# Scores of both maps of a row together, with second passes over 64 contraction rows

**Trace summary.** How to read it: one execution, slowest core, us unless ns; L and a number is a source line. 1 busy time by engine, 2 the same in 40 slices (tenths; PEclk the granted TensorE clock), 3 DMA queues, 4 the chain that set the end, 5 groups by cost and what they waited for, 6 DMA issues and landing times. The chain is left out here.

```text
span 1849.7 us, 25976 instructions
## 1 busy us (share of the span) xinstructions
PE 1816.2 (98%) x9034; PEld 1530.4 (83%) x9034; DVE 1249.0 (68%) x2347; ACT 883.8 (48%) x1686; POOL 372.5 (20%) x351
## 2 busy tenths in 40 slices
PE   6999999999999999999999999999999999999998
PEld 4888888888888888888888888887888888888886
DVE  5467666667667775777656776787766876776676
ACT  5555655667666766643324211353333232344444
POOL 2246332111111111134220000012322323200011
PEclk9999999999999999999999999999999999999999
DMA  7533333122231232244336571135656566469522
GB/s 238 147 98 103 91 94 83 38 81 59 81 91 47 58 92 103 103 131 137 107 124 206 156 240 50 46 148 168 214 178 206 196 233 239 137 245 405 195 89 91
DMA packets 191161, 256.47 MB, mean 139 GB/s; under 512 B 9812, under 2 KB 132820, under 8 KB 187592
## 3 DMA queue, kind: packets, MB, share of 16 engines
q1 hardware_dynamic: 188968, 254.99, 42.0%
q10 hardware_dynamic: 2080, 0.04, 0.1%
HBM read 176.28 MB, written 71.63 MB: 134 GB/s over the span
## 5 line engine op out<-in xcount | busy, mean ns | idle before, releaser
L216 PE MATMUL ps<-h_hi,w_hi 128*128 128x512 f32 x888 | 362.1, 408 | 4.2 <-PEq L627 1.8
L218 PE MATMUL ps<-h_hi,w_lo 128*128 128x512 f32 x888 | 347.7, 392 | 0.0
L217 PE MATMUL ps<-h_lo,w_hi 128*128 128x512 f32 x888 | 347.3, 391 | 0.0
L819 POOL TENSOR_TENSOR w_lo<-w_raw,w_hi 128x256 fp32r<-128x256 f32 x148 | 109.4, 771 | 511.4 <-ACT w_hi L876 511.4
L216 PEld LDWEIGHTS ps<-h_hi,w_hi 128*128 128x128 f32 x888 | 167.6, 189 | 36.9 <-issue 2.8
L218 PEld LDWEIGHTS ps<-h_hi,w_lo 128*128 128x128 f32 x888 | 167.1, 188 | 37.0
L217 PEld LDWEIGHTS ps<-h_lo,w_hi 128*128 128x128 f32 x888 | 167.8, 189 | 29.2
L1044 DVE CUSTOM_DVE_ANT_0 probs_bc<-ps,bias 128x640 f32<-128x640 f32 (+7 forms) x128 | 90.6, 708 | 76.6 <-PE ps L1200 31.4
L2184 POOL TENSOR_TENSOR bias<-w_raw 128x512 f32<-128x512 f32 x20 | 29.0, 1448 | 516.3 <-DMA w_raw<-in_w_gate_up 504.7
L216 PE MATMUL ps<-down_ring_w,down_ring_a 128*128 128x512 f32 x308 | 119.8, 389 | 0.0
L217 PE MATMUL ps<-down_ring_w,down_ring_a 128*128 128x512 f32 x308 | 119.8, 389 | 0.0
(11 more groups left out here) (350 smaller groups left out, 4471.2 us busy)
## 6 DMA issues: line engine op xcount, KB each, us to landing
w_raw<-in_w_in SPq DMA_DIRECT2D x50, 512.0 KB, 5.0
w_raw<-in_w_gate_up SPq DMA_DIRECT2D x44, 512.0 KB, 3.8
k_stack<-k_stack SPq DMA_DIRECT2D x24, 512.0 KB, 5.5
gate_in<-gates_scratch SPq DMA_DIRECT2D x24, 512.0 KB, 3.7
down_rows<-in_w_down SPq DMA_DIRECT2D x11, 1024.0 KB, 7.1
hidden_scratch<-hidden_stage SPq DMA_DIRECT2D x22, 512.0 KB, 4.7
weight_sums_scratch<-weight_sums SPq DMA_DIRECT2D x11, 1024.0 KB, 4.9
gates_scratch<-gate_sigmoid SPq DMA_DIRECT2D x21, 512.0 KB, 2.9
```

The lines of the kernel that those rows point to most:

```text
L216: nc.tensor.matmul(out, w_hi, x_hi, start=first, stop=False)
L217: nc.tensor.matmul(out, w_hi, x_lo, start=False, stop=False)
L218: return nc.tensor.matmul(out, w_lo, x_hi, start=False, stop=last)
L819: last = nc.gpsimd.tensor_tensor(w_lo[part], w_raw[part], w_hi[part].bitcast(F32), ALU.subtract)
```

**Old kernel.**

| what | value |
|---|---|
| median of 3 runs | 1852.16 us (1851.07 to 1852.24) |
| the profiled execution: its time, its span | 1851.62 us, 1849.7 us |
| TensorE busy, matmul | 1816.2 us (98%) |
| VectorE, ScalarE, GpSimd busy | 1249.0 us (68%), 883.8 us (48%), 372.5 us (20%) |
| from 125 to 179 us: TensorE, VectorE, ScalarE busy | 52.33, 36.51, 30.26 us of 54 |
| from 179 to 233 us: the same | 53.10, 34.73, 32.23 us of 54 |
| granted TensorE clock in both | 1.00 |
| TensorE waiting for L1091 (mix), 71 to 285 us | 4.4 us, 6 times, longest 0.9 us |

**Computes.**

```python
def step(args):
    q_blk, i = args                      # 128 queries
    ...
    s = jnp.einsum("bqhmd,bkhmd->bhmqk", q_blk, k).astype(jnp.float32) * scale
    s = jnp.where(allowed, s + bias.astype(jnp.float32)[None, :, None], NEG_INF)
    p = jax.nn.softmax(s, axis=-1)
    a = p[:, :, 0] - lam * p[:, :, 1]
    return jnp.einsum("bhqk,bkhe->bqhe", a.astype(v.dtype), v)
```

**Modification.** A new function `score_maps` issues the scores of both maps of row i together. Per piece it issues a first pass over 128 contraction rows for each map, and then a second pass over 64 rows for each: partitions 0 to 63 for map 0 and 64 to 127 for map 1 (`near`). These hold the high part of q against the low part of k, so the product of the two low parts is no longer computed in these units. Both maps are signalled at once at the end, and the scores of row i wait until both maps of row i - 1 have been read. In the step loop the pair is issued at even steps; before, one map was issued at every step. Units of the other kinds are unchanged.

```diff
+            def score_maps(c, i):
+
+                par, n = c["par"], i + 1
+                s = 2 * i
+                if s == 0:
+                    pe.wait_ge(proj_out, 6 * c["unit"] + 4)
+                    pe.wait_ge(k_shifted, 32 * c["unit"] + 32)
+                if s >= 2:
+                    pe.wait_ge(scores_read, c["step"] + s)
+                if s == STEPS // 2:
+                    pe.wait_ge(proj_out, 6 * c["unit"] + 9)
+                pieces, width = halves_of(n)
+                rows = slice(i * P, (i + 1) * P)
+                for piece in range(pieces):
+                    keys, cols = slice(piece * width, (piece + 1) * width), slice(piece * HALF, piece * HALF + width)
+                    for m in range(2):
+                        nc.tensor.matmul(scores[m][:, cols], q_st[:, par, m, rows], k_st[:, par, 2 * m, keys], start=True, stop=False)
+                    for m in range(2):
+                        near = slice(m * HD, (m + 1) * HD)
+                        last = nc.tensor.matmul(scores[m][:, cols], q_st[near, par, m, rows], k_st[near, par, 2 * m + 1, keys],
+                                                start=False, stop=True)
+                last.then_inc(scores_ready, 2)
...
-                score(b, c, 0)
-                score(b, c, 1)
+                if b == 0:
+                    score_maps(c, 0)
+                else:
+                    score(b, c, 0)
+                    score(b, c, 1)
...
                 for s in range(STEPS + 1):
-                    if s + 2 < STEPS:
+                    if s + 2 < STEPS and b == 0 and s % 2 == 0:
+                        score_maps(c, s // 2 + 1)
+                    elif s + 2 < STEPS and b > 0:
                         score(b, c, s + 2)
                     if s in turns:
                         turn_probs(b, c, s)
```

**Predicted.** It took TensorE to bound the first kind of unit: 2.2 us a unit saved, 2.0 us of switches eating that, 3.2 us of waits, 13 us in four units. It predicted 1865 us, range 1853 to 1874.

**Effect.** The kernel now needs 1.9% more time.

| kernel | median | ratio to before, 95% interval |
|---|---|---|
| before | 1852.28 us (1851.07 to 1852.55, 6 runs) | |
| after | 1887.72 us (1884.9 to 1890.25, 6 runs) | 1.019 (1.018 to 1.020) |

The change makes the kernel 35.4 us slower. The profiled execution of after has a span of 1883.0 us against 1849.7 us, 33.3 us more. It arises in the four units of the first kind. Each unit turns v (TensorE transposes it) with eight passes that the timeline shows as one row; from the first unit's to the fifth's, it took 74.86 to 301.04 us before (226.2 us) and 74.11 to 334.40 us after (260.3 us), 34.1 us more, or 8.5 us a unit.

What follows compares the result with a forecast made beforehand.

Steps and rivals of the forecast that it cites:

- TensorE bounds these units, so every wait is time: First kind of attention unit: TensorE busy 52 to 53 of every 54 us, so each new wait adds time.
- The second passes on different halves overlap: Each row's second passes, 64 rows for either map: expected to overlap, saving at best 2.2 us a unit.
- Going in and out of 64 rows costs 0.17 us a piece, which just eats the saving: Twelve pieces a unit, two switches each at 0.08 to 0.09 us: 2.0 us, eating the saving of 2.2 us.
- The waits add 3.2 us a unit: New TensorE waits on VectorE's reads and mix in each first-kind unit: 3.2 us a unit, 13 us in four.
- The two predicted places: Wait for the mix before TensorE turns, about 0.8 us later; next row's scores awaiting the other map's read, 1.9 us.
- The smaller waits: Rows 5 and 8 of a unit, other waits mostly hidden by projection pieces: 0.5 us together.
- the forecast of 13 us: Added TensorE waits in the four first-kind units, 3.2 us each, taken as the net slowdown.
- its best case: Switches drain little and projection pieces hide the waits: up to 4 x 2.2 us off, 1844 us; faster by over 0.2%: 0.11.

**Why the prediction was right on the direction and wrong on the size.**

Forecast were 1865 us, 1853 to 1874; measured 1887.7 us, against 1852.3 us before. The main cause is the coupling of the two maps: scores of a row are issued only when both maps of the row before have been read, and are handed over only when both are done. So TensorE, which bounds these units, stands still twice a unit for 1.4 and 1.65 us, and its clock drops at these waits. With the coupling alone, and full second passes, the kernel took 1878.1 us, 25 of the 35 us. The 64-row passes add 8 to 10 us to it: 1887.7 against 1878.1 us, or 1877.5 against 1869.6 us where both kernels had their waits filled and the clock was full.

A unit is one head; its eight rows of queries make 12 pieces of up to 512 key columns.

Point by point:

- "TensorE bounds these units, so every wait is time" held. The time from the first unit's transposes of v to the fifth's grew by 34.1 us, which is the whole loss.
- "The second passes on different halves overlap" held: a pair holds the stream of TensorE for 0.43 us from start to start, and so does a single one in the kernel that kept the maps apart.
- "Going in and out of 64 rows costs 0.17 us a piece, which just eats the saving" failed. It is 0.39 us: 0.09 going in, 0.20 in the 64-row pass before the next full one can start, and 0.10 in the first full pass after. Twelve pieces are 12 x 0.39 = 4.7 us a unit, against 9 x 0.227 = 2.0 us saved; that is a loss of 2.6 us a unit where the prediction had 0.2 us gained. I had taken the price from passes whose stationary operand (the one loaded into the array ahead of a pass) has 8 columns; here it has 128. The traces fit that as the reason: at either change of the row count the load begins only with its own pass, not during the pass before, and two loads of 0.19 us are 0.38 us here, two of 0.08 to 0.09 us are 0.17 us there. No run varied the columns alone.
- "The waits add 3.2 us a unit" held as idle time, less well in its parts. In the third unit TensorE waited 0.29, 1.40, 1.65 and 0.60 us, 3.94 us in all, against 0.90 before: 3.0 us more. The two predicted places were right: the mix before the fifth row is turned (0.5 us more, forecast 0.8), and VectorE's read of the other map, which stands behind its split of the next unit's projection (1.65 us, forecast 1.9). The smaller waits came to 0.89 us, forecast 0.5. With that split one step later the 1.65 us in front of the seventh row's scores were gone, 1.01 us stood before a projection piece instead, and the kernel took 10.0 us less, most of it by a low clock in one unit in place of four. A stop costs a little more than its idle figure, which begins at the modelled end of the matmul before: 1.56 us out of the stream for 1.41 us idle. With full passes and the waits filled so that the clock held, the coupled order still took 17 us more than the kernel before, 4.3 us a unit.
- The term that was missing is the clock: the prediction reckoned with full clock throughout. At two waits of 1.4 and 1.65 us with only five transposes between them TensorE went to its lower level, in all four units; in the first it ran 112.0 to 116.1 us at a granted 0.50 while busy throughout. Filling the two waits with useless matmuls held the clock at 1.00 and made the kernel 10.2 us faster (1877.5 us). In the kernel with full passes the same filling gave 8.5 us.

In sum, from kernels that differ by one step each: waits about 17 us, low clock 9 to 10, 64-row passes 8 to 10. That these add up to 35 us proves nothing, since each chain of such steps leads from the kernel before to the kernel after; the intervals leave some 3 us of doubt on each. Against the forecast of 13 us, the low clock brings 9 to 10 us that were not reckoned with, the price of the 64-row passes another 9 to 11, and the waits some 4 more. The forecast of a slower kernel was right for a reason that held, the waits; that its range missed came from the other two. (Its own terms add up to 1864 us, and its best case to 1843, where it wrote 1865 and 1844; that changes nothing.)

**What to carry to other kernels.**

Two streams that are read in turn are a double buffer: a change that issues and waits for them as a pair takes the slack out, so ask which read on the slower engine then stands in front of the next issue, and behind what other work. Where TensorE is the bound, count waits like these (1.4 and 1.65 us close together) twice, once as themselves and once as a possible stretch at half clock behind them. Passes over 64 rows have to pay for going in and out each time: here 0.39 us a stay, while a pair of 512 columns saves 0.23 us. By these figures, and as an estimate, a stay needs at least two such pairs to break even; no run tried it. With one pair a stay, leave the full passes as they are.

**What the runs showed of the hardware.**

- One 64-row pass of 512 columns between full passes holds the stream for 0.43 us, two on opposite halves for 0.43 us as well; a plain full pass for 0.23 us.
- At the change from 128 to 64 rows and back, the weight load begins with its own pass (91.58 and 92.01 us), and not during the pass before as between full passes (92.12 us for the pass of 92.34). It takes 0.19 us for 128 columns, 0.08 to 0.09 us for 8.
- Useless matmuls in TensorE's waits made a kernel 10.2 us faster; the granted clock of the stretch went from 0.96 to 1.00.
- The same waits do not bring the low clock every time. With 0.8 to 0.9 and 1.65 us in each unit (the kernel before with the common wait alone) the mean granted clock was 0.98 in two of the four stretches and 1.00 in the others; with 1.41 and 1.01 us (the split one step later) the low level came in one unit of four. That last kernel took 1876.4 us in an execution with a mean clock of 0.998 and 1883.4 us in one with 0.991.
